# Reordered attention stages: value waits, exponentials, vector additions and one product

## What was changed

In layer A the scores of a new group wait for the queries and keys only, and the wait for the group's values moves to the value product. DVE adds the partial projection into the residual ("first") before it makes a weight's low part, and the last unit's sums come after the addition of that step. One product of the projection (output block 2, heads 4 and 5) moves ahead of the last split. In layer B the score's wait for values moves in the same way, and ACT takes the exponentials ("exp", before "ce") ahead of the head norm's instructions; DVE's part ("mix") keeps its place.

```diff
@@ -2650,7 +2650,7 @@
                 ATTA.append(("t", step - 2))
             if step == 37:
                 ATTA.append(("second", 0))
-        ATTA.append(("split", 3))
+        ATTA += [("third", 0), ("split", 3)]
 
         def stick(i):
 
@@ -2727,6 +2727,13 @@
                                 e.wait_ge(s, v)
                         e.wait_ge(*split_done(AT_WAO + 4))
                         outa_product(e, bs, j, range(4, 6))
+                if what == "third":
+                    bs = [BR.take("oa", 2, h) for h in range(2)]
+                    for b in bs:
+                        for s, v in b.before:
+                            e.wait_ge(s, v)
+                    e.wait_ge(*split_done(AT_WAO + 5))
+                    outa_product(e, bs, 2, range(4, 6))
                 if what == "lin":
                     p, j = i
                     n = atta_weights(p, j)
@@ -2756,9 +2763,7 @@
                     if i == 0:
                         e.wait_ge(*SA.pool.to("zero"))
                     if i % 9 == 0:
-                        e.wait_ge(*PA.act.to("v", i // 9, 3))
                         e.wait_ge(*PA.dve.to("qk", i // 9, 3))
-                        e.wait_ge(*PA.dve.to("v", i // 9, 4))
                     for a in range(2):
                         b = XR.take("z", i, a)
                         for s, v in b.before:
@@ -2804,6 +2809,9 @@
                     hs, t, qs, n = stick(i)
                     real_, meta = weights_of(i)
                     b, r = BR.of("wTm", i), qs.stop - qs.start
+                    if i % 9 == 0:
+                        e.wait_ge(*PA.act.to("v", i // 9, 3))
+                        e.wait_ge(*PA.dve.to("v", i // 9, 4))
                     e.wait_ge(*SA.act.to("w", i))
                     for k in range(t + 1):
                         for a, (hp, par) in enumerate(hs):
@@ -2887,11 +2895,13 @@
         def atta_dve(e):
             for what, i in ATTA:
                 if what == "first":
-                    split_lo(e, AT_WAO + i // 2 + 3, True)
                     e.wait_ge(*OA.pe.to("first", i))
                     for h, (n0, n1) in enumerate(HALVES2):
                         b, r = BR.of("fa", i, h), R[:, i, n0:n1]
                         e.tensor_tensor(r, r, b.ap[:, 0:n1 - n0], ALU.add).then_inc(*b.free(OA.dve, "first", i))
+                    if PARTSA[i] == 35:
+                        stick_sums(e, 35)
+                    split_lo(e, AT_WAO + i // 2 + 3, True)
                 if what == "split":
                     k = 2 * i + 1
                     e.wait_ge(*OA.act.to("hi", k))
@@ -2927,8 +2937,6 @@
                     for a, ks, z in read(i):
                         y = x[:, a, ks]
                         e.scalar_tensor_tensor(out=y, in0=z, scalar=0.0, in1=y, op0=ALU.max, op1=ALU.add).then_inc(*SA.dve.up("keep", i))
-                    if i == 35:
-                        stick_sums(e, i)
 
         def atta_pool(e):
             zero_a(e)
@@ -2954,6 +2962,9 @@
             for i in range(8):
                 n = AT_WAO + 4 + i // 2
                 if i < 2:
+                    m = outa_product(e, outa_banks(i), i, range(6, 8))
+                elif i == 2:
+                    e.wait_ge(*split_done(n))
                     m = outa_product(e, outa_banks(i), i, range(6, 8))
                 else:
                     bs = [BR.take("oa", i, h) for h in range(2)]
@@ -3155,7 +3166,7 @@
         PARTS = (24, 25, 26, 28, 29, 30, 32, 33)
         for step in range(39):
             def units(*lags):
-                return [(f, step - lag) for f, lag in lags if 0 <= step - lag < 32 and (f[0] == "c" or (step - lag) % 4 == 3)]
+                return [(f, step - lag) for f, lag in lags if 0 <= step - lag < 32 and (f[0] != "h" or (step - lag) % 4 == 3)]
 
             ATTB += units(("c0", 0), ("c2", 3), ("c1", 2), ("h1", 6))
             p, n = step // 8, step % 8
@@ -3165,7 +3176,7 @@
                 ATTB.append(("first", PARTS.index(step)))
             if step in (34, 37):
                 ATTB.append(("second", range(4, 6) if step == 34 else range(6, 7)))
-            ATTB += units(("h3", 7), ("h2", 6), ("ce", 0))
+            ATTB += units(("exp", 0), ("h3", 7), ("h2", 6), ("mix", 0))
             ATTB += [("late", (p + 1, j)) for j in js]
             if step in PARTS:
                 ATTB.append(("sum", PARTS.index(step)))
@@ -3250,8 +3261,6 @@
                         e.wait_ge(*LM.act.to("mask"))
                     if i % 8 == 0:
                         e.wait_ge(*PD.dve.to("rotated", i // 8, 3, 1))
-                        e.wait_ge(*PD.act.to("v", i // 8, 3))
-                        e.wait_ge(*PD.dve.to("v", i // 8, 4))
                     for a in range(2):
                         for h in range(len(spans)):
                             b = XR.take("score", i, a, h)
@@ -3288,6 +3297,9 @@
                     e.wait_ge(*DA2.act.to("turned", i))
                     if i == 0:
                         e.wait_ge(*PD.pool.to("zero"))
+                    if i % 8 == 0:
+                        e.wait_ge(*PD.act.to("v", i // 8, 3))
+                        e.wait_ge(*PD.dve.to("v", i // 8, 4))
                     for k in range(q + 2):
                         at = 4 if k == q + 1 else k
                         m = e.matmul(b.ap[:, 0:128], VD[:, k, cols(hh, 128)], w.ap[:, cols(at, 128)], start=k == 0, stop=k == q + 1)
@@ -3352,7 +3364,7 @@
                         b = XR.of("score", i, 0, h)
                         e.wait_ge(*DA2.pe.to("score", i, 0, h))
                         e.activation(x.ap[:, k0:k1], b.ap[:, 0:k1 - k0], ACT.Copy, scale=0.125).then_inc(*b.free(DA2.act, "scores", i))
-                if what == "ce":
+                if what == "exp":
                     hh, q, q0, kl, spans = unit(i)
                     x, v = SCD.of(i), VCD.of(i).ap
                     e.wait_ge(*DA2.dve.to("max", i))
@@ -3463,7 +3475,7 @@
                     b, r = BR.of("oa", "b", i), R[:, i, 16:T2]
                     e.wait_ge(*OB_.pe.to("first", i))
                     e.tensor_tensor(r, r, b.ap[:, :], ALU.add).then_inc(*b.free(OB_.dve, "first", i))
-                if what == "ce":
+                if what == "mix":
                     hh, q, q0, kl, spans = unit(i)
                     vec, x = VCD.of(i), SCD.of(i).ap
                     v = vec.ap
```

## What the kernel has to compute

```python
def stick_breaking_attention(q, k, v):       # layer A, 16 heads of 64
    z = einsum('bhqd,bhkd->bhqk', qb, kf) * scale
    past = key_pos[None, :] < q_pos[:, None]
    log_keep = where(past, log_sigmoid(-z), 0.0)
    after = cumsum(log_keep, axis=3, reverse=True) - log_keep
    w = where(past, exp(log_sigmoid(z) + after), 0.0)
    return einsum('bhqk,bhkd->bhqd', w, v)

def differential_attention(q1, q2, k1, k2, v, lam):   # layer B, 8 heads
    w = softmax(q1 @ k1.T) - lam * softmax(q2 @ k2.T)  # causal
    return w @ v

# second_block, per layer:
h = h + merge_heads(o) @ w_o      # layer B: o is first head-normed
h = h + square(relu(rmsnorm(h) @ w_in)) @ w_out
```

## Baseline

| What | Value |
|---|---|
| Time, median of 3 runs | 2668.34 us (2667.97 to 2669.3) |
| The profiled execution's own time | 2668.14 us |
| Span of the profiled execution | 2666.3 us, granted TensorE clock 0.99 |
| PE busy | 2505.5 us (94%) |
| DVE busy | 1201.6 us (45%) |
| ACT busy | 1054.4 us (40%) |
| POOL busy | 832.3 us (31%) |
| Chain that ended last | PE 73%, DMA 12%, DVE 8%, ACT 4%, issue 2% |

### Its profile

How to read it: one execution, slowest core, us unless ns; L and a number is a source line. 1 busy time by engine, 2 the same in 40 slices (tenths; PEclk the granted TensorE clock), 3 DMA queues, 4 the chain that set the end, 5 groups by cost and what they waited for, 6 DMA issues and landing times.

```text
span 2666.3 us, 41335 instructions
## 1 busy us (share of the span) xinstructions
PE 2505.5 (94%) x16426; PEld 2068.2 (78%) x16426; DVE 1201.6 (45%) x2093; ACT 1054.4 (40%) x2157; POOL 832.3 (31%) x538
## 2 busy tenths in 40 slices
PE   8999899999979888889999989999998999999999
PEld 6877787888755555556988879999998887788887
DVE  7868864332242111113365662334478887412212
ACT  5447555432222111124355554332234555532231
POOL 0005654212311322100311007554541110565563
PEclk9999999999989999999999999999999999999999
DMA  4333212333469999995311113333322111233331
GB/s 143 87 90 103 80 56 73 104 94 99 166 264 415 426 426 426 426 421 233 96 49 57 40 41 87 93 91 88 96 88 64 48 48 40 69 98 95 103 95 63
DMA packets 314961, 378.71 MB, mean 142 GB/s; under 512 B 10496, under 2 KB 284160, under 8 KB 290448
## 3 DMA queue, kind: packets, MB, share of 16 engines
q1 hardware_dynamic: 313616, 371.84, 39.6%
q0 software_dynamic: 1152, 4.19, 0.5%
HBM read 371.74 MB, written 4.26 MB: 141 GB/s over the span
## 4 chain that ended last, share of the span: by engine, by line
PE 73%; DMA 12%; DVE 8%; ACT 4%; issue 2%; POOL 0%; SPq 0%; ACTq 0%; DVEq 0%; POOLq 0%
DMA early<-in_w_up_e 11%; PE bank L2523 6%; PE bank L2524 6%; PE bank L2525 6%; PE bank L2017 5%; PE bank L445 5%; PE bank L447 5%; PE bank L446 5%; PE bank L3031 5%; PE bank L3030 5%; PE bank L3032 4%; PE bank L1204 1%; PE bank L2776 1%; PE bank L1205 1%; PE bank L1206 1%
## 5 line engine op out<-in xcount | busy, mean ns | idle before, releaser
L2498 POOL TENSOR_TENSOR split<-keep,split 128x1024 fp32r<-128x1024 f32 x143 | 347.6, 2432 | 479.7 <-ACT split L2472 479.7
L2523 PE MATMUL bank<-x_hi,split 128*128 128x264 f32 (+1 forms) x1280 | 395.9, 309 | 0.7 <-DVE x_lo L2560 0.7
L2524 PE MATMUL bank<-x_lo,split 128*128 128x264 f32 (+1 forms) x1280 | 390.5, 305 | 0.0
L2525 PE MATMUL bank<-x_hi,split 128*128 128x264 f32 (+1 forms) x1280 | 390.1, 305 | 0.0
L2472 ACT ACTIVATE split<-keep 128x1024 fp32r<-128x1024 f32 x192 | 201.1, 1051 | 254.1 <-PE bank L3032 239.4
L2017 PE MATMUL bank<-early 128*64 128x256 f32 x2048 | 236.6, 384 | 37.8 <-DMA early<-in_w_up_e 30.4
L2017 PEld LDWEIGHTS bank<-early 128*64 128x64 f32 x2048 | 166.1, 138 | 119.3 <-issue 69.4
L2523 PEld LDWEIGHTS bank<-x_hi,split 128*128 128x128 f32 x1280 | 241.8, 189 | 13.6 <-DVE x_lo L2560 1.5
L2524 PEld LDWEIGHTS bank<-x_lo,split 128*128 128x128 f32 x1280 | 241.9, 189 | 10.7 <-issue 0.2
L2525 PEld LDWEIGHTS bank<-x_hi,split 128*128 128x128 f32 x1280 | 240.8, 188 | 9.9
L3068 DVE TENSOR_TENSOR mlp<-mlp,bank 128x264 f32<-128x264 f32 (+1 forms) x96 | 49.5, 515 | 304.4 <-ACT mlp L3047 304.4
(11 more groups left out here) (499 smaller groups left out, 6004.4 us busy)
## 6 DMA issues: line engine op xcount, KB each, us to landing
early<-in_w_gate_e SPq DMA_DIRECT2D x64, 1024.0 KB, 11.0
early<-in_w_up_e SPq DMA_DIRECT2D x64, 1024.0 KB, 11.3
early<-in_w_down_e SPq DMA_DIRECT2D x64, 1024.0 KB, 11.2
early<-in_w_in SPq DMA_DIRECT2D x68, 512.0 KB, 3.7
keep<-in_mlp_w_in SPq DMA_DIRECT2D x64, 512.0 KB, 3.8
keep<-in_mlp_w_out SPq DMA_DIRECT2D x64, 512.0 KB, 3.4
keep<-in_a_w_qkv SPq DMA_DIRECT2D x24, 512.0 KB, 3.6
early<-decay_rows SPq DMA_DIRECT2D x16, 512.0 KB, 3.8
```

Of the source, the lines that this page charges most:

```text
L2498: e.tensor_tensor(lo, x, whole(hi), ALU.subtract).then_inc(*u.free(sig_, "lo", n))
L2523: e.matmul(o, hi[:, k, :], xh, start=k == 0, stop=False, skip_group_check=True)
L2524: e.matmul(o, hi[:, k, :], xl, start=False, stop=False, skip_group_check=True)
L2525: m = e.matmul(o, lo[:, k, :], xh, start=False, stop=k == 7, skip_group_check=True)
```

## A guess before measuring

The prediction took TensorE to bound the kernel where the change acts, so only its idle gaps count. Layer A's 13 us and layer B's 2.5 and 1 us sum to 16.5, less about 2.5: 14 us, so 2654 us, range 2648 to 2661.

## On the chip

| | Before | After |
|---|---|---|
| Time, median of 4 runs | 2668.82 us | 2640.47 us (2639.78 to 2642.03) |
| Span of the profiled execution | 2666.3 us | 2638.0 us |
| Mean granted TensorE clock in it | 0.99 | 0.993 |

The account below looks back on a forecast made before the run.

Parts of the forecast that it names:

- TensorE bounds the attention stages: Layer A's attention: TensorE busy 76.27 of 80 us in one stretch, so only its idle gaps can be won.
- the transposes' waits for score copies, 9.5 us: Layer B: these 9.5 us come mostly from ScalarE's queue of linear work, which stays.
- exponentials ahead of the head norm return 1 us: Layer B: ScalarE's exponentials ahead of the head norm may return 1 us of the transposes' 9.5 us.
- a gap is worth its length: TensorE's idle gaps: every gap that goes is worth its length.
- 13 us in layer A: Layer A: four kinds of gap, counted at 5, 4, 2 and 2 us, together 13 us.
- VectorE's additions ahead of the weights' low parts: Layer A: 4 us from the last "first" product's wait, 2 us from transposes and scores waiting for the same additions.
- The value waits of both layers: Scores' waits for values: 5 us counted of 5.4 in layer A, 2.5 us of 3.1 in layer B.
- the wait for GpSimd: Layer A: the 2.5 us wait for the last head's low part, filled by the moved product, counted at 2 us.
- 2.5 us off for gaps that move to a later wait: Both layers: about 2.5 us taken off the 16.5 us sum for gaps that only move to a later wait.
- The way to end slower, low parts of weights that come late: VectorE's late low parts delay projection products: some 5 us lost, 2673 us; chance 0.04 for slower by over 0.2%.

Follow-up runs that it names:

- the first experiments: First four follow-ups (exponentials put back, exponentials alone, VectorE's two layer A moves alone, gap filled), timed against the kernel before, whose median there was 2669.52 us.

## Looking back

### Why the prediction was half of what came

The kernel ran 28 us faster where 14 us were forecast. The main cause of the outcome is the place of ScalarE's exponentials in layer B: put back behind the head norm with the rest of the change kept, the kernel took 2652.41 instead of 2640.47 us, and moved alone they made the kernel before 10.6 us faster (ratio 0.9955, 0.9938 to 0.9972). In layer A the cause is the same kind of thing, waits of TensorE that a different order takes away: VectorE's two moves alone gave 8.2 us, and the value waits of both layers alone 6.5 us. A second part of the miss, read from the traces and not confirmed by a time, is that some gaps of TensorE had a stretch of half-rate matmuls beside them, which the prediction counted at nothing.

- **That TensorE bounds the attention stages, so that only its idle gaps can be won: right as to the engine.** The MLP between the two attention stages gained nothing, though VectorE was 47 us less busy in 280 us of it; the listed waits of TensorE fell by 19.2 us, and the time fell with them. What came on top is the third point.
- **That the transposes' waits for score copies, 9.5 us, come mostly from ScalarE's linear work and exponentials ahead of the head norm return 1 us: wrong, the step that failed most; the term was 10.6 us by the run with the exponentials moved alone.** In both steps with a 3.6 us wait ScalarE had ended its linear work and stood idle for 3.35 us, because its copy of the normed head waited for a multiplication that VectorE does last; the exponentials stood behind that copy, and VectorE's mix, the score copies and TensorE's transposes behind them. With the exponentials ahead, the wait fell from 9.5 to 2.6 us. With VectorE's multiplication taken early instead, ScalarE's wait in the first of these steps went as well, but the mix started no earlier, as VectorE's own queue grew, and the kernel gained only 5.8 us. Reading the name of the releaser (a score copy on ScalarE) as the cause was the mistake; the chain followed further back shows an idle ScalarE.
- **That a gap is worth its length: too low, as far as the traces show.** In seven places beside gaps of the kernel before, the granted clock was at its lower level for 27.2 us together, after the change for 3.4 us in one place. At half rate this costs at most half of the difference, (27.2 - 3.4) / 2 = 11.9 us, by estimate. The 28.3 us between the spans less the 19.2 us of waits leave 9.1 us for it: in layer A 5.9 us where at most 8.5 us fit, in layer B 3.2 us where at most 3.4 us fit. With dummy matmuls in the gap of 4.5 us the products behind it started every 0.12 instead of 0.22 us, so at that place the gap made the half rate; the whole kernel's time did not move beyond its interval (ratio 0.9998, 0.9988 to 1.0008), so how much of the 9 us the clock gives by itself is not settled by a time. The page "TensorE: Matmul & The Clock Gate" of the Trainium skill, section "HAM oscillation — how this bites in real kernels", puts the cost of low clock at the throttled time times 1 - 1.2/2.4; the two rates of these products agree with that.
- **13 us in layer A: the size was near, its parts were not.** Layer A gave 15.9 us, 10.0 us of them listed waits, and the rest fits the half-rate stretches that went. VectorE's additions ahead of the weights' low parts gave 8.2 us alone (5.6 to 12.3), where 6 us were counted. The value waits of both layers, counted at 7.5 us, gave 6.5 us alone (2.4 to 7.5). With the moved product the wait for GpSimd fell from 2.5 to 0.9 us, 1.6 of the 2 us counted; it was not timed alone.
- **2.5 us off for gaps that move to a later wait: right in kind.** Transposes of layer A waited 2.4 us instead of 0.6 us for VectorE's logarithm work, and in layer B the waits of the head squares' products rose from 4.7 to 6.5 us.
- **The way to end slower, low parts of weights that come late: it did not happen.** After the change the projection of layer A is listed with one wait only, of 0.9 us, for the last head's low part on GpSimd; none for a weight's low part.

The range, 2648 to 2661 us, was missed because the 9.5 us of the transposes were counted at 1 us, and because every term was a gap at no more than its listed length.

### What to carry to other kernels

When a wait names its releaser, follow the chain back until an engine is found that was busy the whole time; an idle engine in the middle, held at the head of its queue by a wait that later instructions don't need, is the place to try a swap of two instructions. Where TensorE sets the time, read the granted clock beside a gap in a narrow window before pricing it: the gap's length is then the lower price, and the length with half of the half-rate stretch the upper one. Freeing one engine by loading another's queue gives back only part: with the multiplication early, VectorE's rotation took 2.0 us longer in the step read above, and the mix started no earlier.

### What the runs showed of the hardware

The same gap was followed by half-rate stretches of different lengths: at the first long wait of layer B 3.4 us in the kernel before, 6.8 us with the exponentials put back in the changed kernel, and 6.8 us with layer A's gap filled, where layer B was as before. The times of the kernel before spread with the clock: of its runs beside the first experiments, one of 2675.46 us had a mean clock of 0.987, one of 2666.65 us 0.990. The four runs of the changed kernel lay between 2639.78 and 2642.03 us.

VectorE's residual adds in the first MLP took 1446 ns each before and 430 ns after, at the same line but for its number, and the landmarks of TensorE show none of it. Groups by line, before and after:

```profile
L3082 DVE TENSOR_TENSOR lasting<-lasting,mlp 128x264 f32<-128x264 f32 x64 | 89.9, 1446 | 1.1
```

```profile
L3093 DVE TENSOR_TENSOR lasting<-lasting,mlp 128x264 f32<-128x264 f32 x64 | 24.9, 430 | 1.1
```

It is the second add of each pair that differs. In the timelines, its start and that of GpSimd's weight subtraction lie within 20 ns of each other in both kernels. Before:

```profile
1739.56 2.39 POOL L2498 TENSOR_TENSOR split<-keep,split 128x1024 fp32r<-128x1024 f32 x1 [3.41 <-ACT split L2472]
```

```profile
1739.57 2.67 DVE L3082 TENSOR_TENSOR lasting<-lasting,mlp 128x264 f32<-128x264 f32 x1
```

After:

```profile
1729.54 2.71 POOL L2498 TENSOR_TENSOR split<-keep,split 128x1024 fp32r<-128x1024 f32 x1 [3.10 <-ACT split L2472]
```

```profile
1729.56 0.43 DVE L3093 TENSOR_TENSOR lasting<-lasting,mlp 128x264 f32<-128x264 f32 x1
```

Before, GpSimd takes 2.39 us and the add 2.67 us; after, the add takes 0.43 us and GpSimd 2.71 us. By these lengths one of the two is held up by the other, the add by GpSimd before and GpSimd by the add after. What turned it round is not shown: GpSimd's start is listed first in both, by 10 and 20 ns. From 1700 to 1980 us TensorE was busy for 280 of 280 us in both, and VectorE for 137.5 and 90.3 us, so these 47 us of VectorE time cost nothing. The page "SBUF — State Buffer" of the Trainium skill, section "Who interferes with whom", says "Issue order, not op shape, decides who blocks". The rows agree that the shape doesn't decide, as the same two shapes come out either way; which of the two was issued first can't be told from starts 10 and 20 ns apart.
